# A second block's GLU projections and 31-tap convolution placed beside the first block's delta rule, in an eight-core hybrid decoder layer

### Which function is being tuned?

```python
h = rmsnorm(x)
u = h @ w_in                      # columns: conf_val | conf_gate | q k v | z | beta | a
glu = conf_val * sigmoid(conf_gate)
c = causal_dwconv(glu, 31 taps)   # 512 channels
conf_out = silu(layernorm(c))
q, k, v = silu(causal_dwconv(qkv, 4 taps))      # q and k L2-normed
o, S = gated_delta_rule(q, k, v, g, beta, S0)   # state carried along the sequence
o = rmsnorm(o) * silu(z)
x = x + concat(conf_out, o) @ w_out
x = x + W_down(silu(gate) * val)  # [gate|val] = dwconv(rmsnorm(x) @ w_up, 3 taps), width 2816
x = x + (p @ w_ple) * sigmoid(x @ w_ple_gate)
y = rmsnorm(x)
```

### Which lines change?

The four GLU units and the four convolution units of the second block (block 1) leave `projections(1)` and are appended to the dense units beside the first block's delta rule, behind `norm_units(1)`. The order of the weight groups follows: the second block's first two input groups now stand ahead of the second half of the first `w_out`. Since the dense units are dealt out in proportion, the total of `cols` rises from 1464 to 1840 and those already there move earlier. PE's first GLU unit of block 1 waits for the drained transposes of that block's input.

```diff
@@ def weight_groups():
     for b in range(len(BLOCKS)):
-        out += [("wi", b, g) for g in (range(6) if b else (2, 3, 4, 5, 0, 1))]
-        if b:
-            out += ffn_groups(b - 1)
+        out += [("wi", b, g) for g in (range(2 if b == 1 else 0, 6) if b else (2, 3, 4, 5, 0, 1))]
+        out += ffn_groups(b - 1) if b else [("wi", 1, g) for g in range(2)]
         out += [("wo", b, 1)]
@@ def projections(b):
-    for k in range(4 if b else 0):
+    for k in range(4 if b > 1 else 0):
         yield ("glu", b, k)
-    conv = {g: [("cconv", b, 0, g)] for g in range(4)} if b else {}
+    conv = {g: [("cconv", b, 0, g)] for g in range(4)} if b > 1 else {}
@@ def beside_first(b):
     out += [("ln", b, piece, 0) for piece in range(5)]
-    return [(mix_cols(u), [u]) for u in out] + [(40, us) for us in norm_units(b + 1)]
+    early = [("glu", b + 1, k) for k in range(4)] + [("cconv", b + 1, 0, g) for g in range(4)]
+    return [(mix_cols(u), [u]) for u in out] + [(40, us) for us in norm_units(b + 1)] + [(mix_cols(u), [u]) for u in early]
@@ def pe_program(pe):  # kind == "glu"
                 if k % 2 == 0:
                     weights(("wi", b, k // 2))
+                if b == 1 and k == 0:
+                    for t in range(nt):
+                        pe.wait_ge(*drained("hT", b, t, "mix"))
```

### What does the profiler show before the change?

How to read it: one execution, slowest core, us unless ns; L and a number is a source line. 1 busy time by engine, 2 the same in 40 slices (tenths; PEclk the granted TensorE clock), 3 DMA queues, 4 the chain that set the end, 5 groups by cost and what they waited for, 6 DMA issues and landing times.

```text
span 1542.9 us, 41142 instructions; the slowest of 8 cores (1525.8 to 1542.9 us)
## 1 busy us (share of the span) xinstructions
PE 1251.8 (81%) x14800; PEld 709.5 (46%) x14800; DVE 714.9 (46%) x1279; ACT 560.3 (36%) x1080; POOL 350.2 (23%) x859
## 2 busy tenths in 40 slices
PE   3786653987899889878998679857888898799896
PEld 1445443444555544435555335534555544455442
DVE  3345456413566556234565455122666556334225
ACT  2443331226435333253443142244444323233104
POOL 4411053103234212023332111013233101212000
PEclk9899767989999999889999889878999999899998
DMA  8831027613645597325545946113544487455361
GB/s 146 173 60 36 2 69 200 138 34 61 117 89 103 120 195 167 72 56 90 108 88 119 170 131 128 30 30 57 89 84 87 78 146 193 74 101 102 65 127 69
DMA packets 31201, 154.33 MB, mean 100 GB/s; under 512 B 3872, under 2 KB 8992, under 8 KB 17184
## 3 DMA queue, kind: packets, MB, share of 16 engines
q0 software_dynamic: 18720, 113.94, 42.2%
q1 hardware_dynamic: 12288, 37.77, 7.0%
HBM read 250.81 MB, written 15.55 MB: 173 GB/s over the span
## 4 chain that ended last, share of the span: by engine, by line
PE 70%; issue 12%; DVE 7%; ACT 7%; DMA 3%; POOL 1%; DVEq 0%; ACTq 0%; SPq 0%; POOLq 0%
PE pb L967 20%; PE pb L1006 10%; PE pb L663 6%; PE pb L954 4%; PE pb L752 3%; PE pb L989 3%; PE pb L1032 3%; PE pb L648 2%; PE pb L652 2%; PE pb L835 2%; PE pb L854 1%; PE pb L782 1%; PE pb L637 1%; PE pb L765 1%; PE pb L684 1%
## 5 line engine op out<-in xcount | busy, mean ns | idle before, releaser
L967 PE MATMUL pb<-hTf,wr 128*128 128x512 bf16 x1408 | 334.5, 383 | 4.9 <-ACT sig L1256 2.1
L967 PEld LDWEIGHTS pb<-hTf,wr 128*128 128x128 bf16 x1408 | 131.0, 99 | 142.7 <-issue 15.0
L1006 PE MATMUL pb<-wr,uniA 128*128 128x512 bf16 x704 | 166.7, 389 | 12.3 <-DVE uniA L1604 7.5
L663 PE MATMUL pb<-hTa,wr 128*128 128x512 bf16 x512 | 137.5, 421 | 12.0 <-issue 9.2
L1006 PEld LDWEIGHTS pb<-wr,uniA 128*128 128x128 bf16 x704 | 67.9, 100 | 88.4 <-issue 19.7
L1657 POOL DMA_DIRECT2D wr<-w_up x44 | 25.8, 587 | 333.0 <-PE pb L967 213.7
L1204 ACT ACTIVATE PTm<-pb 128x512 bf16<-128x512 f32 x102 | 61.0, 598 | 96.8 <-PE pb L835 96.6
L1604 DVE SCALAR_TENSOR_TENSOR uniA<-pb,consts_sb,sig 128x512 bf16<-128x512 f32 x88 | 62.0, 746 | 56.2 <-ACT sig L1256 56.2
L663 PEld LDWEIGHTS pb<-hTa,wr 128*128 128x128 bf16 x512 | 50.8, 105 | 79.6 <-issue 39.6
L637 PE MATMUL pb<-ident_b,hb 128*128 128x128 bf16 x408 | 34.9, 236 | 62.8 <-DVE hb L1310 51.4
L1471 DVE CAST Pm<-pb 128x512 bf16<-128x512 f32 x85 | 58.3, 686 | 54.3 <-PE pb L840 54.3
(11 more groups left out here) (348 smaller groups left out, 2336.9 us busy)
## 6 DMA issues: line engine op xcount, KB each, us to landing
wr<-w_up POOLq DMA_DIRECT2D x44, 1024.0 KB, 8.7
wr<-w_in POOLq DMA_DIRECT2D x24, 1024.0 KB, 9.3
wr<-w_down POOLq DMA_DIRECT2D x16, 1024.0 KB, 8.5
wr<-w_pg POOLq DMA_DIRECT2D x8, 1024.0 KB, 9.9
y_p<-uniC SPq DMA_DIRECT2D x16, 512.0 KB, 2.9
uniC<-x_p SPq DMA_DIRECT2D x13, 512.0 KB, 9.2
uniA<-x_p SPq DMA_DIRECT2D x13, 512.0 KB, 18.5
wr<-w_down POOLq DMA_DIRECT2D x8, 768.0 KB, 8.0
```

What stands on the lines that cost most here:

```text
L663: ins = pe.matmul(o[:, 0:c1 - c0], lhsT=w[:, kc, (c % 4) * 128:(c % 4 + 1) * 128], rhs=hta(c0, c1)[:, kc, :], start=kc == 0, stop=kc == 7)
L967: ins = pe.matmul(o[:, 0:c1 - c0], lhsT=wbuf(("wu", b, i))[:, kc, q * 128:(q + 1) * 128], rhs=htf(c0, c1)[:, kc, :], start=kc == 0, stop=k ...
L1006: ins = pe.matmul(bank("down", b, h, t), lhsT=act_rows(t * 128, t * 128 + 128)[:, k0 + kk, :], rhs=wbuf(("wd", b, h, g))[:, kk, :], start= ...
```

### How fast was the old version?

| what | value |
|---|---|
| median of 3 runs | 1542.99 us (1539.38 to 1543.98) |
| the profiled execution: its own time / span of its slowest core | 1543.93 us / 1542.9 us |
| spans of the eight cores | 1525.8 to 1542.9 us |
| mean granted TensorE clock, by core | 0.917 to 0.922 |
| PE busy | 1251.8 us (81%), 14800 matmuls |
| DVE busy | 714.9 us (46%) |
| ACT busy | 560.3 us (36%) |
| POOL busy | 350.2 us (23%) |
| chain that ended last, by engine | PE 70%, issue 12%, DVE 7%, ACT 7%, DMA 3%, POOL 1% |

### Did it help?

Slower: a run takes 0.68% more time than it did.

The changed kernel took 1553.14 us (median of 4 runs, 1551.44 to 1554.59) against 1541.24 us for the kernel before on the same chip (4 runs, 1539.38 to 1543.98): a ratio of 1.0068, 95% interval 1.0037 to 1.0098. It is slower, by 0.7%; the forecast was 1532 us and faster. Medians are of all executions of a kernel; ratios and intervals leave out executions in which the cores of one die showed a lower granted clock than the others and ran longer.

What follows compares the result with a forecast made beforehand. It took PE to be bound by others in the sample tile's last heads and itself the bound in the second block's projections; -27 + 9 + 2 - 3 + 7 = -12 us, shaded to -11, gave 1532 us, range 1520 to 1544.

Steps and rivals of the forecast that it cites:

- 27 us leave a full stage: Second block's projections: eight GLU matmul groups, about 14 us, and four convolution pieces, about 13 us, leave a stage PE keeps busy.
- 7 us of new waits: Second block's projections: coefficient chain and feed-forward norms lose the cover of GLU and convolution, costing 7 us.
- Two stages matter: Only the sample tile's last heads (PE busy 11.5 of 29 us) and the second block's projections (33 of 41) count.
- I put the last head's end 9 us later: Sample tile's heads: GLU units wait for the last transposed tile and their drains delay state casts, costing 9 us.
- The convolution pieces fit beside the output's norm, with perhaps 2 us over: Between last head and first output projection: the four moved convolution pieces fit beside the norm, costing perhaps 2 us.
- 3 us back: First output projection: it should find the full clock, its first group having taken 3.57 us instead of 1.89; 3 us gained.
- The strongest way to the other side: GLU groups at half clock between heads (another 14 us), slow w_out load, output projection some 25 us later: about 1548 us.

### Why was the prediction wrong?

The main cause: the second block's projections did become shorter, by 29.4 us (96.7 to 67.3), and the first output projection by 1.8, but the work was not put into free time. Three stretches ahead of that projection grew by 12.4, 11.6 and 10.6 us, 34.6 in all, so the first feed-forward part began 3 us later than before instead of 12 earlier. The largest of the three came from the faster pace of units that the change did not mean to move: that pace alone, with no unit taken out of the second block's projections, took 1556.62 us. All that follows the start of the feed-forward part took 6 us more. The kernel took 1553.14 us against 1541.24, a ratio of 1.0068 (1.0037 to 1.0098).

"27 us leave a full stage", less "7 us of new waits" there: too small a gain. The stage lost 29.4 us and no new waits came; PE's idle time in it fell from about 19 to 13 us. The coefficient chain that was to lose its cover still held PE up for 2.6 us, no more than before.

"Two stages matter": this is the step that failed most. The stage ahead of the two, the delta rule of the first block, was put at nothing and lost 12.4 us. The units beside that delta rule are dealt out in proportion to a total, and the change raised that total by 376, from 1468 to 1844 as the kernel's own sum has it (not 1464 and 1840). So the units that were already there came earlier as well. With the pace alone changed and nothing moved across the output projection, the stretch to the first state head took 158.2 us instead of 146.0, and the kernel 1556.62 us, 1.0113 times the time before. The pieces that had filled the waits of the third tile were packed into the second, which grew from 37.8 to 47.3 us, with more waits on issue (7.7 instead of 3.5 us ahead of the pieces' matmuls) and a granted clock of 0.78 instead of 0.92 (all means over the eight cores); the third gave back only 2.0 us, though it had lost three quarters of its matmuls (156 instead of 660), and the first tile grew by 3.5 us. The forecast counted what was added and not what the addition pushed.

"I put the last head's end 9 us later": the mechanism held and the size was near. The heads took 48.6 us instead of 37.0, 11.6 more. The GLU groups added 13.1 us to PE's busy time there (20.5 to 33.6) and took only 1.5 us off its idle time (16.9 to 15.4): the waits were not filled. In the trace the first GLU group waits 5.33 us for the last transposed tile, which DVE drains only behind a state update of 4.21 us, and the casts for the next heads stand behind the GLU products. With the GLU units early and the convolution at its old place, the heads took 13.0 us more than at the same pace without them, and the projections 9.8 less (the order of the weight loads changes with the GLU units): they do not pay between the heads.

"The convolution pieces fit beside the output's norm, with perhaps 2 us over": refuted. From the last head to the output projection it took 22.8 us instead of 12.2; with the pieces put back it took 11.8. The 496 small matmuls ran from 281.37 to 303.16 us, 22 us where the forecast had 13 from the same pieces between qkv units. Two things made them longer, here as means over the eight cores (19.9 us in all, where it had been 13.4). The matmuls themselves took 12.7 us at a granted clock of 0.63, where they had taken 8.7 us at 0.97 between the large groups of the qkv units. And PE stood idle with nothing to issue for 7.2 us in all, where it had been 4.7 in one stop. On the slowest core it stopped twice, for 4.21 and 4.39 us, and between the stops stood 128 matmuls with their 128 weight loads. In the trace's records of the instruction DMA queue, 16 KB blocks were moved from 286.8 and 294.7 us on (1 us each), and PE went on at 289.31 and 297.15, 2.5 and 2.4 us after the move began; on all eight cores it was 2.3 to 3.6 us. That these moves brought PE's own instructions is inferred from this timing. The Trainium skill says in "Runtime: NRT & Kernel Launch", section "Instruction fetch mechanics", that an engine's instructions are fetched in 16 KiB blocks of 256 and that crossing into a new block is mostly hidden. The block size agrees with this trace. The second part holds for some crossings only: the last 217 of these matmuls, with their weight loads more than one block, ran through, while the two stops of over 4 us were not hidden. Still, the pieces alone paid: 11.2 us lost ahead of the output projection, 19.2 gained behind it.

"3 us back" from the full clock in the first output projection: right in kind, 1.8 us; the granted clock there rose from 0.88 to 1.00 (means over the eight cores).

The strongest way to the other side was given as GLU groups at half clock. Only the first took 3.57 us and the others mostly 1.89, and the wait for w_out was not what held PE; that the measured 1553 us lie near its 1548 is luck.

What the forecast had no thought of: PSUM banks. The change shifts the rotation of the eight-bank ring, and the third block's z units come to share banks with the delta rule. That stretch grew by 8.5 us, in a part of the kernel that the diff does not touch. The kernel before, with nothing but this rotation, took 1552.67 us, 1.0078 times its time, and its third block's stretch grew by 9.5 us, of which later stretches gave back 6.9. But the changed kernel with the rotation undone took 1553.66 us: that stretch was 111.2 us again while the stretches behind it took 10.8 us more than in the changed kernel. The two effects don't add. Why the later stages of that kernel stay 4.7 us above the kernel before is open. It isn't the bank numbers, which were the same. The four waits that the change gives TensorE, put alone into the kernel before, gave 1544.22 us (1.0017, interval 0.9995 to 1.0040); the stage in which half of the excess stood (154.1 us instead of 151.8) took 151.7 with them, but up to some 3 us in the rest are not excluded.

That the region could win at another pace is not shown either. With the first block's own units at (nearly) their old places the kernel took 1547.67 us (1.0043, 1.0019 to 1.0067). The stage ahead of the heads then took 151.3 us, but the feed-forward part began as late as in the changed kernel, at 383.1 us, since the input norms then crowded the heads: on one core the third head waited 10.46 us for a cast that stood behind them.

### What carries over to other kernels?

Where units are dealt out in proportion to a total, adding units moves all the others: look first at what the new pace takes from the waits that were filled. Idle time of TensorE inside a serial chain is only free if the drains of the filler do not stand ahead of the chain's next step on the other engines. After any reordering, compare the bank numbers of units far behind the edit as well, and keep long runs of very small matmuls apart with large ones.

### What was not expected of the hardware?

- 32-row matmuls back to back ran slower than the same ones between groups of 128x512: 496 of them took 22 us on one core, with two stops of 4.21 and 4.39 us in which PE had nothing to issue. PE went on 2.5 and 2.4 us after the move of a 16 KB block began. Beside the stops there is the granted clock, 0.54 to 0.61 in the three runs between the stops, where the first 124 of the kernel before had 1.00.
- Three bank numbers, shared between z units and the delta rule, cost a stretch of 111 us 8.5 to 9.5 us, though the waits that the timeline shows there are only 1.7 to 2.2 us each. The granted clock in that stretch fell from 0.930 to 0.875 and 0.869 as well.
- The third tile of the delta rule, with 146 instead of 664 matmuls, had 0.64 granted instead of 0.79. But the second tile, with 1150 instead of 676, also fell, from 0.95 to 0.74: the number of matmuls in a stretch did not tell the clock.
